# Latent attention's weights turned by a diagonal product, values held stationary

### What does this kernel compute?

```python
def _causal_attention(q, k, v, scale):      # q, k: 96 wide per head, v: 64 wide
    ...
    s = jnp.einsum('bqhd,bkhd->bhqk', qi, k) * scale
    s = jnp.where(kpos[None, :] <= qpos[:, None], s, -1e30)
    p = jax.nn.softmax(s, axis=-1)
    return jnp.einsum('bhqk,bkhd->bqhd', p, v)
...
o = _causal_attention(q, k, v, (MLA_NOPE + MLA_ROPE) ** -0.5)
return o.reshape(B, S, MLA_HEADS * MLA_V) @ w_out
```

### What was edited?

The row sums of the latent softmax no longer divide the output. VectorE takes their reciprocals once all twelve row maxima of the head step are done, and multiplies them into four copies of the identity, which gives four diagonal 128 x 128 matrices (`inverse`). TensorE turns the latent weights by a product with the block stationary and the diagonal moving, in place of a transpose. The values (128 x 64) are then the stationary operand and the turned weights the moving one, which leaves the output with its 64 channels on the partitions, so the turn of the output and VectorE's pass over it go. The turned weights lie by key block in rows of the buffer, which makes a key block's later queries contiguous. ScalarE copies the output out once a head, after the copies of the turned mixed weights. The differential half keeps its order of operands.

```diff
@@ -126,7 +126,7 @@
     lora_ready=(1, 0, 0, 0, 0, 0),
     q_ready=(0, 2, 0, 0, 0, 0), kv_ready=(0, 2, 0, 0, 0, 0), diff_copied=(0, 2, 0, 0, 0, 0),
     diff_ready=(0, 2, 0, 0, 0, 0), max_ready=(0, 24, 0, 0, 0, 0), exp_ready=(0, 24, 0, 0, 0, 0), mix_ready=(0, 8, 0, 0, 0, 0),
-    oa_ready=(0, 2, 0, 0, 0, 0), pads_ready=(1, 0, 0, 0, 0, 0), rot_ready=(0, 4, 0, 0, 0, 0),
+    norm_ready=(0, 2, 0, 0, 0, 0), pads_ready=(1, 0, 0, 0, 0, 0), rot_ready=(0, 4, 0, 0, 0, 0),
     scan_ready=(0, 4, 0, 0, 0, 0), h_ready=(0, 4, 0, 0, 0, 0),
     
     ob_ready=(0, 0, 4, 0, 0, 0), gelu_done=(0, 0, 1, 0, 0, 0),
@@ -135,9 +135,9 @@
     merged_ready=(0, 0, 0, 12, 0, 0),
     ln_var=(0, 0, 0, 0, 4, 0), ln_root=(0, 0, 0, 0, 4, 4), ln_ready=(0, 0, 0, 0, 4, 0),
 )
-HEAD_BANK = dict(q=4, kv=6, d01=5, oa=4, C=7, qT=6, d23=4, kT=5, gate0=7, dq=4, dk=5, s1t1=4, s2t1=5, gate1=6, gate2=4,
+HEAD_BANK = dict(q=4, kv=6, d01=5, C=7, qT=6, d23=4, kT=5, gate0=7, dq=4, dk=5, s1t1=4, s2t1=5, gate1=6, gate2=4,
                  pv1=5, pv2=7)
-HEAD_FIRST, HEAD_PROJ = ("q", "kv"), ("d01", "oa", "C", "qT", "d23", "kT")
+HEAD_FIRST, HEAD_PROJ = ("q", "kv"), ("d01", "C", "qT", "d23", "kT")
 HEAD_REST = ("gate0", "dq", "dk", "s1t1", "s2t1", "gate1", "gate2", "pv1", "pv2")
 LOW = dict(B=0, s0=1, s12=2, a1=3, a2=4)
 HEAD_USE, HEAD_COUNT = {}, {b: len(LOW) * HEADS for b in range(4)} | {b: 0 for b in range(4, 8)}
@@ -157,14 +157,13 @@
             place(_n, _h)
     if _h < HEADS:
         for _n in HEAD_PROJ:
-            if _n not in ("oa", "C"):
+            if _n != "C":
                 place(_n, _h)
             elif _h > 0 and _h % 2 == 0:
                 place(_n, _h - 1)
         for _n in HEAD_REST:
             place(_n, _h)
     else:
-        place("oa", _h - 1)
         place("C", _h - 1)
 for _h in range(HEADS):
     for _n, _k in LOW.items():
@@ -313,7 +312,7 @@
     turn_tmp = heads_only.take(2, SEQ)
     bu = heads_only.take(2, 2, SEQ)
     turned = heads_only.take(2, SEQ)
-    softmax_st, oa_tok = heads_only.take(12, TT), heads_only.take(TT, P)
+    softmax_st, inverse = heads_only.take(12, TT), heads_only.take(TT, P)
     assert heads_only.at <= base + 20480
     heads_only.at = base + 20480
     w_gate = heads_only.take(KD, GATE_W)
@@ -321,7 +320,15 @@
     diff_qkv = heads_only.take(TT, 3 * 64)
     dqT, dkT = heads_only.take(SEQ), heads_only.take(SEQ)
 
-    p0, p1, p2, pT = (heads_only.take(P * TT * (TT + 1) // 2) for _ in range(4))
+    p0, p1, p2 = (heads_only.take(P * TT * (TT + 1) // 2) for _ in range(3))
+    pT = heads_only.take(5, 3 * P)
+    pT_flat = pT.rearrange("p a b -> p (a b)")
+
+    def turned_part(t):
+        return pT[:, t // 3:t // 3 + t + 1, t % 3 * P:t % 3 * P + P]
+
+    def turned_blocks(kb, t0, t1):
+        return pT_flat[:, 3 * P * kb + P * t0:3 * P * kb + P * t1]
 
     def causal_part(p, t, a=0, b=None):
         start = P * t * (t + 1) // 2
@@ -593,7 +600,7 @@
             for i in range(3):
                 if i == 1:
                     sp.wait_ge(raised["rms_mean"], at("rms_mean", "join", 1))
-                    emptied_head(sp, "oa", HEADS - 1)
+                    emptied_head(sp, "pv1", HEADS - 1)
                     filled_head(sp, "C", HEADS - 1)
                 mine = slice(i * KD, (i + 1) * KD)
                 sp.dma_start(gates[:, mine, :], gates_d.rearrange("(c p) n -> p c n", p=P)[:, mine, :]).then_inc(gates_in[i], 16)
@@ -718,14 +725,6 @@
             emptied(pe, 3, "front", 1)
             pe.wait_ge(w_lora_in, 32)
 
-            def turn_oa(c):
-
-                pe.wait_ge(raised["oa_ready"], at("oa_ready", "heads", 2, c))
-                b = claim_head(pe, "oa", 2 * c + 1)
-                for t in range(TT):
-                    mm = pe.transpose(psum[:, b, t * P:(t + 1) * P], oa_tok[:, t, :], ident)
-                mm.then_inc(full[b], 1)
-
             def c_products(c):
 
                 pe.wait_ge(raised["h_ready"], at("h_ready", "heads", 4, c))
@@ -736,22 +735,44 @@
                         mm = pe.matmul(psum[lane, b, :], cT[:, i, c, lane], states[:, tile, i, :], start=(i == 0), stop=(i == 1))
                 mm.then_inc(full[b], 1)
 
-            def turn_p(h, a, p, ready):
-
+            def turn_weighted(h):
+
+                pe.wait_ge(raised["norm_ready"], at("norm_ready", "heads", h % 2 + 1, h // 2))
                 for t in range(TT):
-                    pe.wait_ge(raised[ready], at(ready, "heads", {"exp_ready": 12, "mix_ready": 4}[ready] * (h % 2) + t + 1, h // 2))
-                    claim(pe, t, "heads", low(f"a{a}", t, h))
+                    pe.wait_ge(raised["exp_ready"], at("exp_ready", "heads", 12 * (h % 2) + t + 1, h // 2))
+                    claim(pe, t, "heads", low("a1", t, h))
                     for kb in range(t + 1):
-                        mm = pe.transpose(psum[:, t, kb * P:(kb + 1) * P], causal_part(p, t, kb * P, (kb + 1) * P), ident)
+                        mm = pe.matmul(psum[:, t, kb * P:(kb + 1) * P], causal_part(p0, t, kb * P, (kb + 1) * P), inverse[:, t, :],
+                                       start=True, stop=True)
                     mm.then_inc(full[t], 1)
 
-            def weigh_values(h, a, v):
-
-                b = claim_head(pe, f"pv{a}", h)
+            def turn_mixed(h):
+
                 for t in range(TT):
-                    emptied(pe, t, "heads", low(f"a{a}", t, h))
+                    pe.wait_ge(raised["mix_ready"], at("mix_ready", "heads", 4 * (h % 2) + t + 1, h // 2))
+                    claim(pe, t, "heads", low("a2", t, h))
                     for kb in range(t + 1):
-                        mm = pe.matmul(psum[:, b, t * 64:(t + 1) * 64], causal_part(pT, t, kb * P, (kb + 1) * P), v(kb),
+                        mm = pe.transpose(psum[:, t, kb * P:(kb + 1) * P], causal_part(p1, t, kb * P, (kb + 1) * P), ident)
+                    mm.then_inc(full[t], 1)
+
+            def weigh_turned(h):
+
+                b = claim_head(pe, "pv1", h)
+                half = slice(h % 2 * 64, h % 2 * 64 + 64)
+                for t in range(TT):
+                    emptied(pe, t, "heads", low("a1", t, h))
+                for kb in range(TT):
+                    mm = pe.matmul(psum[half, b, kb * P:TT * P], v_h[:, kb, :], turned_blocks(kb, kb, TT),
+                                   start=(kb == 0), stop=(kb == TT - 1))
+                mm.then_inc(full[b], 1)
+
+            def weigh_values(h, v):
+
+                b = claim_head(pe, "pv2", h)
+                for t in range(TT):
+                    emptied(pe, t, "heads", low("a2", t, h))
+                    for kb in range(t + 1):
+                        mm = pe.matmul(psum[:, b, t * 64:(t + 1) * 64], turned_blocks(kb, t, t + 1), v(kb),
                                        start=(kb == 0), stop=(kb == t))
                 mm.then_inc(full[b], 1)
 
@@ -802,7 +823,6 @@
                 diff_product(0)
                 diff_product(1)
                 if hh == 0 and c > 0:
-                    turn_oa(c - 1)
                     c_products(c - 1)
                 pe.wait_ge(raised["q_ready"], at("q_ready", "heads", hh + 1, c))
                 turn_head("qT", lambda t: q_h[:, t, :], 96)
@@ -852,15 +872,14 @@
                     if t:
                         mm.then_inc(full[b], 1)
                 gate_tile(1)
-                turn_p(h, 1, p0, "exp_ready")
+                turn_weighted(h)
                 gate_tile(2, 0, 4)
-                weigh_values(h, 1, lambda kb: v_h[:, kb, :])
-                turn_p(h, 2, p1, "mix_ready")
+                weigh_turned(h)
+                turn_mixed(h)
                 gate_tile(2, 4, KD)
-                weigh_values(h, 2, diff_values)
-
-            turn_oa(3)
-            emptied_head(pe, "oa", HEADS - 1)
+                weigh_values(h, diff_values)
+
+            emptied_head(pe, "pv1", HEADS - 1)
 
             def merge_products(n, i):
 
@@ -1093,10 +1112,11 @@
                 filled(act, i, "front", 2 if i < 3 else 1)
                 copy((bT, cT)[i // 2][:, i % 2].rearrange("p c n -> p (c n)"), psum[:, i, :]).then_inc(free[i], 1)
 
-            def take_oa(c):
-
-                b = filled_head(act, "oa", 2 * c + 1)
-                copy(oaT[:, c, :], psum[:, b, :]).then_inc(free[b], 1)
+            def take_oa(h):
+
+                b = filled_head(act, "pv1", h)
+                half = slice(h % 2 * 64, h % 2 * 64 + 64)
+                copy(oaT[half, h // 2, :], psum[half, b, :]).then_inc(free[b], 1)
 
             for h in range(HEADS):
                 c, hh = divmod(h, 2)
@@ -1123,8 +1143,6 @@
                     copy(diff_qkv[:, 2 * i:2 * i + 2, :], psum[:, b, 0:384].rearrange("p (t n) -> p t n", t=2)).then_inc(free[b], 1)
 
                 take_diff(0)
-                if hh == 0 and c > 0:
-                    take_oa(c - 1)
                 b = filled_head(act, "qT", h)
                 copy(qT[0:96, :], psum[0:96, b, :]).then_inc(free[b], 1)
                 take_diff(1)
@@ -1138,7 +1156,7 @@
 
```

(14 more changed lines are left out.)

### What does the profiler show before the change?

One profiled execution on the slowest core, in us unless ns is written; L12 is line 12 of the kernel. 1 busy time (PEld: TensorE's weight loads), 2 busy tenths in 40 slices (PEclk: granted clock), 3 DMA queues, 4 the chain that ended last, 5 costly groups with the idle time before them and its releaser, 6 DMA issues.

```text
span 2391.8 us, 25138 instructions
## 1 busy us (share of the span) xinstructions
PE 2112.4 (88%) x9208; PEld 1110.3 (46%) x9208; DVE 870.1 (36%) x1981; ACT 548.3 (23%) x1127; POOL 577.4 (24%) x514
## 2 busy tenths in 40 slices
PE   7999999989979888788399999999999798877873
PEld 4677666634443333332146766665445343322321
DVE  4466676633331111110345566766323211100103
ACT  2544444400010000000124444444000110000002
POOL 1656556500000000000035655564000000000000
PEclk9999999999969999999789999999999799999996
DMA  7131221351669999999632212223516699999995
GB/s 209 36 98 40 67 71 45 133 210 39 280 252 425 425 426 426 426 425 425 242 81 67 67 40 71 71 71 120 219 72 277 259 425 426 425 426 425 427 419 201
DMA packets 146977, 555.37 MB, mean 232 GB/s; under 512 B 40720, under 2 KB 85520, under 8 KB 121232
## 3 DMA queue, kind: packets, MB, share of 16 engines
q1 hardware_dynamic: 137616, 536.73, 56.7%
q0 software_dynamic: 9216, 16.80, 1.9%
HBM read 530.41 MB, written 39.85 MB: 238 GB/s over the span
## 4 chain that ended last, share of the span: by engine, by line
PE 65%; DMA 29%; DVE 3%; issue 1%; ACT 1%; SPq 0%; POOLq 0%; DVEq 0%; ACTq 0%
PE psum L823 14%; PE psum L993 11%; DMA sb<-in_moe_w_up 9%; DMA sb<-in_moe_w_down 9%; DMA sb<-in_moe_w_gate 9%; PE psum L790 7%; PE psum L882 7%; PE psum L913 5%; PE psum L830 3%; PE psum L754 3%; PE psum L702 2%; PE psum L878 2%; PE psum L696 2%; PE psum L745 1%; PE psum L778 1%
## 5 line engine op out<-in xcount | busy, mean ns | idle before, releaser
L993 PE MATMUL psum<-sb 128*64 128x512 f32 x3072 | 719.6, 625 | 141.2 <-DMA sb<-in_moe_w_gate 70.4
L993 PEld LDWEIGHTS psum<-sb 128*64 128x64 f32 x3072 | 224.2, 143 | 612.6 <-issue 425.8
L1045 ACT COPY sb<-psum 128x512 f32<-128x512 f32 (+5 forms) x452 | 215.8, 521 | 859.8 <-PE psum L1016 333.3
L823 PE MATMUL psum<-sb 128*128 128x512 f32 x768 | 344.5, 595 | 0.0
L1612 DVE TENSOR_TENSOR sb<-sb,psum 128x512 f32<-128x512 f32 x32 | 22.0, 688 | 591.7 <-PE psum L993 591.7
L823 PEld LDWEIGHTS psum<-sb 128*128 128x128 f32 x768 | 141.0, 190 | 158.3 <-issue 158.3
L882 PE MATMUL psum<-sb 128*128 128x512 f32 x384 | 173.9, 608 | 11.5 <-DVE sb L1483 5.1
L790 PE MATMUL psum<-sb 128*128 128x192 f32 x1024 | 176.0, 328 | 0.0
L790 PEld LDWEIGHTS psum<-sb 128*128 128x128 f32 x1024 | 165.2, 190 | 12.1 <-issue 12.1
L1783 POOL DMA_INDIRECT sb<-x_mid,row_x x32 | 32.8, 1025 | 556.4 <-DVE row_x L1596 528.9
L1136 ACT ACTIVATE sb<-sb 128x128 f32<-128x128 f32 (+2 forms) x192 | 107.6, 561 | 80.6 <-DVE sb L1394 78.2
(11 more groups left out here) (272 smaller groups left out, 2509.1 us busy)
## 6 DMA issues: line engine op xcount, KB each, us to landing
sb<-in_moe_w_gate SPq DMA_DIRECT2D x64, 2048.0 KB, 36.2
sb<-in_moe_w_up SPq DMA_DIRECT2D x64, 2048.0 KB, 37.1
sb<-in_moe_w_down SPq DMA_DIRECT2D x64, 2048.0 KB, 36.3
sb<-in_w_in SPq DMA_DIRECT2D x16, 1536.0 KB, 6.4
sb<-in_w_in SPq DMA_DIRECT2D x24, 512.0 KB, 5.9
gates_d<-sb SPq DMA_DIRECT2D x48, 256.0 KB, 2.0
sb<-gates_d SPq DMA_DIRECT2D x6, 2048.0 KB, 9.5
sb<-in_ssm_w_glu SPq DMA_DIRECT2D x8, 1024.0 KB, 8.2
```

Source lines behind the costliest of these rows:

```text
L823: mm = pe.matmul(psum[:, b, :], w_gate[:, k, j * P:(j + 1) * P], xT[:, k, :], start=(k == 0), stop=(k == KD - 1))
L993: mm = pe.matmul(psum[half, ebank[stage], :], lhs[:, k, half], w[:, i].rearrange("p k n -> p (k n)")[:, first(k):first(k) + BANK], start=( ...
L1045: copy = lambda o, i: act.copy(o, i)
```

### How fast was the old version?

| what | value |
|---|---|
| median of 3 runs | 2393.17 us |
| profiled execution, its own time | 2393.59 us |
| its span in the trace | 2391.8 us |
| TensorE busy (PE) | 2112.4 us, 88% |
| VectorE busy (DVE) | 870.1 us, 36% |
| ScalarE busy (ACT) | 548.3 us, 23% |
| GpSimd busy (POOL) | 577.4 us, 24% |
| share of the chain that ended last | PE 65%, DMA 29%, DVE 3% |
| turns of weights (L745) | 320 matmul records, mean 273 ns |
| value products (L754) | 640 matmul records, mean 272 ns |
| turns of the latent output (L726) | 32 matmul records, mean 273 ns |

### What was predicted before the run?

TensorE's gapless queue was taken to bound the head stage: 1.3 + 2.1 - 0.3 = 3.1 us a head, times 16 heads, about 50 us, cut to 47, giving 2440 us, range 2422 to 2455 us.

### Did it help?

The kernel now needs 2.2% more time.

The changed kernel takes 2446.56 us, the median of 4 runs (2444.07 to 2447.84), against 2393.03 us before (4 runs): a ratio of 1.0224 with a 95% interval of 1.0211 to 1.0236. It is slower by 53.5 us. The profiled execution was the fastest of the four, 2444.07 us, and its span is 50.5 us longer than the span before.

The account below looks back on a forecast made before the run.

Parts of the forecast that it names:

- Ten transposes become twenty passes, 1.3 us a head: Turning the latent weights on TensorE: ten single-pass transposes, 1.25 us, become twenty passes, about 2.4 us; about 1.3 us more a head.
- The value products cost the same turned, 20 short passes or 8 long ones: Weighing the values on TensorE: twenty short passes become eight long ones, near 2.2 us, the same as now; nothing gained.
- A wait for the diagonals, 2.1 us a head: Before the latent turns TensorE stands still until VectorE, after all twelve maxima, makes the diagonals: 2.0 to 2.6 us, taken as 2.1.
- The output turns save 0.3 us a head, and the end of the heads saves nothing: Dropped output turn, 0.61 us once in two heads, saves about 0.3 us a head; earlier finish before the merge brings almost nothing.
- The stages behind the heads start later by as much: The expert stage starts later by as much as the heads lose, since its buffers come free after the merge.
- VectorE's dropped pass over the output and ScalarE's copies are off the path: In the head stage, VectorE's rescale of the output and ScalarE's copies are off the path; no time was counted for them.
- The sum, 50 us, cut to 47 because some of the wait may be absorbed: Head stage total: 3.1 us a head, times 16 heads, about 50 us; some wait may be absorbed, so 47 us.
- The way to the other side, a product in one pass and diagonals that are ready: One-pass diagonal product and diagonals ready before TensorE asks: only saved turns count, about 2387 us; faster by over 0.3% given 2%.

### Why was the prediction right?

The forecast was 2440 us with a range of 2422 to 2455 us; 2446.56 us was measured. The main cause of the loss is TensorE's queue in the head stage, which had no gap before and sets the time there. The change made it longer by a second matmul record for each turned block ("second pass"), and stopped it once a head until VectorE had made the diagonals. With the second pass alone in the kernel before, the time was 2411.7 us (18.9 us more). With the diagonals made earlier, the changed kernel fell from 2446.6 to 2420.2 us (26.4 us less). With both left out it took 2389.9 us, against 2392.8 us of the kernel before on the same chip.

Point by point:

- *Ten transposes become twenty passes, 1.3 us a head.* Right. The turns have twenty matmul records, and the next product starts 2.33 us after the first of them, where it was 1.09 us: 1.24 us a head. Of that 0.10 us belong to the stop ahead of it, since twenty such records took 2.23 us in the kernel before with its latent turns made products by the identity, where they had nothing to wait for. The Trainium skill (TensorE: Matmul & The Clock Gate, Terms) calls transpose mode four times faster for float32. These runs agree on the direction, but for these 128 x 128 blocks the factor is 2.0 (2.23 to 1.09 us, ten blocks each, nothing to wait for).
- *The value products cost the same turned, 20 short passes or 8 long ones.* Nearly. The step went from 2.18 to 2.30 us, and with the small shifts beside it this is 0.26 us a head that the sum did not have, about 4 us in 16 heads. It eats most of what the output turns gave.
- *A wait for the diagonals, 2.1 us a head.* Right in kind, a little large in size. VectorE finishes the last maximum 0.5 us after TensorE could begin the turns (0.9 us in the fifth head of a layer), and the reciprocal and the diagonal product then stand between them. The turns start 1.62 to 1.66 us later in seven of the eight heads of a layer and 2.93 us later in the fifth, 1.8 us on average. The 2.1 us were read from the fifth head, where 2.0 to 2.6 us were expected. There the size was too small, since the diagonal product took 1.59 us and not at most 1.24 us; for the other heads it was too large. The reason given for the difference, VectorE alone or beside GpSimd, does not hold: GpSimd runs a product at that moment in every head. In fourteen of the sixteen it started after VectorE's, and VectorE's took 0.69 us; in the fifth of each layer it started first.
- *The output turns save 0.3 us a head, and the end of the heads saves nothing.* Right. The three heads of a layer that had an output turn in them are 0.43 us shorter by its absence. The last head ended 1.3 us sooner than it would have, which with the three makes 5 us in two layers, as forecast. The wait of the merge for gates from memory then grew from 2.54 to 3.95 us, because those gates depend on the last gate products and not on the end of the head: the merge went on 16.6 and 16.7 us after these began, before and after the change.
- *The stages behind the heads start later by as much.* Right. The first head of the second layer starts 25.8 us later (1285.82 us against 1260.05 us), and 24.0 us of it are the heads of the first.
- *VectorE's dropped pass over the output and ScalarE's copies are off the path.* Right. VectorE's total is 868.3 us against 870.1 us and ScalarE's is 11.6 us longer, and neither shows in the length of a head.
- *The sum, 50 us, cut to 47 because some of the wait may be absorbed.* The cut was wrong. Nothing of the wait was absorbed in the heads: they grew by 47.8 us in the profiled execution, and 2.7 us more came outside them. The uncut 50 us is near the span's difference (50.5 us), and the medians differ by 53.5 us. That 50 us came so close is in part luck: the wait was put 0.3 us a head too high, and the value step, put at no cost, took 0.26 us a head.
- *The way to the other side, a product in one pass and diagonals that are ready.* Neither held. Had both, the time would have been near the 2389.9 us that the kernel without either cost took (it was 3.2 us shorter than the kernel before at a place between the layers that the change does not touch); the forecast had put 2387 us on it.

The account of the profiled execution is thus, in the heads: about 29 us for the wait (about 1.65 us in seven heads and 2.93 us in one, twice), about 20 us for the turns (1.24 us in 16 heads), 4 us for the value step, and 5 us less for the output turns, together the 48 us of the heads. 26.2 us of the wait show as idle time, since the last records before a stop run on 0.16 us into it. Outside the heads lie 2.7 us, as much as the two waits of the merge for the gates grew by (5.1 to 7.8 us). The span grew by 50.5 us.

### What carries over to other kernels?

A scale folded into a turn is not free on TensorE: here a float32 transpose was one matmul record and a product with a diagonal two, 1.09 and 2.23 us for ten blocks, so where TensorE is the limit, work taken from an idle VectorE is paid on the busy engine. When an operand of TensorE's fixed order comes from another engine, look at when that engine is done with what is queued ahead of it. A block of 0.9 us placed eight maxima earlier was worth 26 us here. And an engine that is 36% busy, as VectorE is here, can still be the one waited for, since what counts is how far it lags at that one point.

### What did the runs show of the hardware?

The same VectorE product over 512 columns with both inputs in SBUF took 0.69 us in fourteen heads of the changed kernel. It took 1.59 and 1.63 us in the fifth head of each layer, where a GpSimd product had started about 0.2 us before it. In the other fourteen GpSimd's product came 0.14 to 0.19 us after VectorE's and took 1.63 to 1.68 us in place of 1.27 us. Whoever started second was the one stretched.

The Trainium skill (SBUF — State Buffer, SBUF: two separate sides) has it that a VectorE instruction with two SBUF inputs and a GpSimd instruction that reads SBUF exclude each other on a shared pair of ports, and that the first to start keeps it for the whole instruction. The fourth and the fifth head of the first layer, one of each kind, agree with it: the second product ended, to within 0.15 us, when it would have if it had begun as the first one ended.

The granted clock of TensorE, told as a share of its upper level of 2.4 GHz, fell in single stretches that differ from kernel to kernel. In the run with the transposes put back and the wait left in, it was 0.68 over the 5.3 us behind the turns of the fifth head of the first layer. Eight records of gate products took 5.29 us there and not 3.60 us. In the same head of the second layer it was 0.50, the lower level of 1.2 GHz, over the ten transposes themselves, which took 2.19 us and not 1.15 us. In the changed kernel it was 0.74 over 8.3 us in the merge. In all three TensorE had just stood idle (2.76, 2.76 and 3.95 us). Behind the idle time of the fifth heads of the changed kernel, 2.77 and 2.76 us, it stayed at 1.00. There the first work behind the stop were twenty records of products, and in the fifth heads where the clock fell it was ten transposes. But products follow the stop in the merge as well, so no run here tells what decides it. Such a stretch cost 1.7 to 3.0 us, and it limits how exactly single heads can be compared. The windows, first from the run with the wait left in, then from the changed kernel:

```profile
320.90:326.20 5.30, 5.30 (x11) 2.00 (x10) 4.67 (x4) 2.81 (x4) 5.07 (x5) 0.68 0.14 53
1523.00:1525.30 2.30, 2.20 (x11) 2.20 (x12) 1.95 (x4) 1.12 (x3) 2.22 (x3) 0.50 0.05 11
```

```profile
325.90:329.50 3.60, 3.60 (x11) 1.41 (x10) 3.31 (x3) 2.56 (x3) 3.44 (x4) 1.00 0.00 0
509.50:517.80 8.30, 8.30 (x19) 3.25 (x20) 3.12 (x5) 0.00 (x0) 0.00 (x0) 0.74 0.00 0
```
